# Conformer block on eight cores: the depthwise convolution in 8 phases, its results copied back by channels, the copies issued by GpSimd

**Profiler page.** The page is one execution under the profiler, slowest core; times in us unless marked ns, Lnnn a source line. Parts: engine busy times, 40 slices in busy tenths (PEclk is TensorE's granted clock), DMA queues, the critical chain, the costliest instruction groups (busy, mean ns, idle before and its releaser), DMA issues.

```text
span 3761.3 us, 54895 instructions; the slowest of 8 cores (3756.8 to 3761.3 us)
## 1 busy us (share of the span) xinstructions
PE 3688.6 (98%) x17693; PEld 1763.0 (47%) x18048; DVE 2574.0 (68%) x3336; ACT 1881.0 (50%) x3753; POOL 420.0 (11%) x577
## 2 busy tenths in 40 slices
PE   7999999999999999999999999999999999999998
PEld 3454444544444445444455444545445444454443
DVE  4558765587657976579675596655976579665777
ACT  4546434564554644555454564445645455454544
POOL 1210012100021000210002100021000210003000
PEclk9999999999999999999999999999999999999999
DMA  8683454834753346234576634637358334352342
GB/s 160 130 152 54 71 98 85 152 54 82 149 156 62 54 80 117 71 61 83 109 146 131 122 68 79 104 74 134 58 95 170 121 61 83 66 107 72 62 83 64
DMA packets 114276, 364.88 MB, mean 97 GB/s; under 512 B 12496, under 2 KB 47568, under 8 KB 89680
## 3 DMA queue, kind: packets, MB, share of 16 engines
q0 software_dynamic: 42624, 275.11, 42.1%
q1 hardware_dynamic: 71376, 86.24, 7.7%
HBM read 569.27 MB, written 33.55 MB: 160 GB/s over the span
## 4 chain that ended last, share of the span: by engine, by line
PE 91%; DVE 3%; ACT 2%; issue 2%; DMA 1%; SPq 0%; POOL 0%; DVEq 0%; ACTq 0%; POOLq 0%
PE ps L204 91%; DMA AR<-AR 1%; DVE X L210 1%; DVE H L220 1%; DVE F L210 1%; ACT AR L207 0%; ACT RS L207 0%; ACT SQ L207 0%; DMA AR<-xT 0%; DVE SQ L210 0%; ACT F L207 0%; DVE X L220 0%; DVE AR L210 0%; ACT L207 0%; DVE AR L220 0%
## 5 line engine op out<-in xcount | busy, mean ns | idle before, releaser
L204 PE MATMUL ps<-H,RING 128*128 128x512 bf16 x9526 | 2128.8, 379 | 26.3 <-DVE H L220 14.2
L204 PEld LDWEIGHTS ps<-H,RING 128*128 128x128 bf16 x9728 | 950.8, 98 | 1157.3 <-issue 37.3
L204 PE MATMUL ps<-AR,RING 128*128 128x512 bf16 (+1 forms) x4512 | 982.3, 373 | 5.4
L207 ACT ACTIVATE AR<-ps 128x512 bf16<-128x512 f32 (+2 forms) x1032 | 572.1, 585 | 581.1 <-PE ps L204 577.6
L220 DVE SCALAR_TENSOR_TENSOR F<-AR,VEC,F 128x1024 f32<-128x1024 bf16 (+1 forms) x552 | 682.5, 1236 | 101.8 <-ACT F L207 62.0
L204 PEld LDWEIGHTS ps<-AR,RING 128*128 128x128 bf16 x4608 | 450.8, 98 | 517.6
L207 ACT ACTIVATE SQ<-X 128x512 bf16<-128x512 f32 x384 | 240.9, 630 | 528.0 <-DVE X L210 527.4
L210 DVE TENSOR_TENSOR X<-ps,X 128x512 f32<-128x512 f32 x512 | 342.3, 686 | 234.2 <-PE ps L204 218.3
L229 POOL DMA_DIRECT2D RING<-wst x270 | 144.9, 540 | 2259.2 <-PE ps L204 2223.7
L207 ACT ACTIVATE GB<-F 128x1024 bf16<-128x1024 f32 (+1 forms) x216 | 205.2, 965 | 327.1 <-DVE F L220 327.0
L220 DVE SCALAR_TENSOR_TENSOR H<-X,VEC,RS 128x512 bf16<-128x512 f32 x320 | 229.3, 768 | 103.2 <-ACT RS L207 103.2
(11 more groups left out here) (88 smaller groups left out, 2171.3 us busy)
## 6 DMA issues: line engine op xcount, KB each, us to landing
RING<-wst POOLq DMA_DIRECT2D x166, 1024.0 KB, 12.4
RING<-wst POOLq DMA_DIRECT2D x64, 704.0 KB, 8.6
RING<-wst POOLq DMA_DIRECT2D x32, 768.0 KB, 11.5
AR<-AR SPq DMA_DIRECT2D x256, 64.0 KB, 2.2
X<-xT SPq DMA_DIRECT2D x64, 256.0 KB, 12.0
yT<-X SPq DMA_DIRECT2D x64, 256.0 KB, 4.8
AR<-xT SPq DMA_DIRECT2D x40, 256.0 KB, 12.0
WX<-wst POOLq DMA_DIRECT2D x8, 1280.0 KB, 20.1
```

What stands on the lines that cost most here:

```text
L204: return Counted() if self.h is None else self.h.matmul(out, lhsT=lhsT, rhs=rhs, start=start, stop=stop)
L207: return Counted() if self.h is None else self.h.activation(out=out, in_=in_, func=func, **kw)
```

**Timings so far.**

- time, median of 3: 3763.32 us (3763.31 to 3763.75)
- the profiled execution's own time: 3762.83 us
- its span, slowest core: 3761.3 us
- spans of the 8 cores: 3756.8 to 3761.3 us
- TensorE matmul busy: 3688.6 us (98%)
- TensorE weight load busy: 1763.0 us (47%)
- VectorE, ScalarE, GpSimd busy: 2574.0 (68%), 1881.0 (50%), 420.0 us (11%)
- chain that ended last: TensorE 91%, VectorE 3%, ScalarE 2%
- queue of GpSimd's DMA (q0): 275.11 MB, 42.1% of 16 engines' span
- queue of SyncE's DMA (q1): 86.24 MB, 7.7%

**Computes.**

```python
h = rms_norm(x, mix_norm_g[l])
proj = h @ w_in[l]
a, gl, u_pool, g_conv, g_pool = jnp.split(proj, split_at, axis=-1)   # 512, 512, 512, 1024, 1024
yc = a * jax.nn.sigmoid(gl)
yc = causal_dwconv(yc, conv_dw_w[l]) + conv_dw_b[l]                  # 31 taps, 512 channels
yc = jax.nn.silu(layer_norm(yc, conv_ln_g[l], conv_ln_b[l]))         # mean and variance over the 512 channels
yc = yc @ w_conv_out[l]
# zp: trailing means of u_pool over 2/4/8/16 positions, minus the token
yp = jnp.einsum("bsgc,gcd->bsgd", zp, w_pool_grp[l]).reshape(b, s, d) * pool_scale[l]
merged = jax.nn.sigmoid(g_conv) * yc + jax.nn.sigmoid(g_pool) * yp
x = x + merged @ w_out[l]
# then cross-attention to the memory, and a gated MLP, each with a residual
```

**Change tried.** The convolution takes 16 channels in 8 phases: 32 groups of 128 columns, with 5 taps of matmul each; four groups fill one PSUM bank (`conv_quad`). ScalarE evicts a quad once, as float32, to one of four staging tiles `STG`; 32 DMA copies per pass, issued by GpSimd, bring it back to channels in `YC`. The layer norm is done there by channels: ScalarE makes value and square of each chunk (`ln_tiles`), TensorE sums both (`ln_sum`, two matmuls where one stood), and VectorE centres and scales. The 16 copies after silu are gone; `branches` reads what silu writes. The copies into phases are 32 of 32 KB in place of 16 of 64 KB, still issued by SyncE. GpSimd issues the copies back behind the ring loads of `filled_behind(p, "upb")`.

```diff
-NVL = 212
-NV = 440
-NG = 16
-NTAP = 9
-TWG = NTAP * 4
+NVL = 176
+NV = 368
+NPH = 8
+NC = 128 // NPH
+NG = 32
+NQ = NG // 4
+NB = T // NPH
+NTAP = 5
+NHALO = NTAP - 1
+TWG = NTAP * NPH
 
...
+LN_BEHIND = {2: (0,), 3: (1,), 5: (2,), 8: (3,), 9: (4,), 10: (5,), 11: (6,), 12: (7,)}
...
-        A_ = GLU
-        CV = [arena(8192 + g * 528, 264, BF16) for g in range(NG)]
-        CVA = arena(8192, NG * 264, BF16)
-        YS = [arena(8192 + g * 512, 256, BF16) for g in range(NG)]
-        YCB = [arena(16640 + g * 1024, 256, F32) for g in range(NG)]
-        YCQ = [arena(16640 + q * 4096, 1024, F32) for q in range(4)]
-        UP = [arena(24704 + i * 4160, 1040, F32) for i in range(2)]
+        CV = [arena(8192 + g * 2 * (NB + NHALO), NB + NHALO, BF16) for g in range(NG)]
+        CVA = arena(8192, NG * (NB + NHALO), BF16)
+        STG = [arena(16640 + i * 2048, ST, F32) for i in range(4)]
+        YC = [arena((0, 4096, 24832, 28928)[c], T, F32) for c in range(4)]
+        A_ = [arena(8192 + c * 2048, T, BF16) for c in range(4)]
+        UP = [arena(24832 + i * 4160, 1040, F32) for i in range(2)]
         MG = [arena(16640 + i * 2048, T, BF16) for i in range(8)]
-        ZP = [arena(33024 + c * 2048, T, BF16) for c in range(4)]
-        TW0 = [GBt[:, 4 * T + i * 128 * NTAP:4 * T + (i + 1) * 128 * NTAP] for i in range(3)]
-        TW = [arena(41216, 128 * NTAP, BF16)]
-        TW += [F[i][:, 0:64 * NTAP].bitcast(BF16) for i in range(2)]
+        ZP = [arena(33152 + c * 2048, T, BF16) for c in range(4)]
+        TW = [GBt[:, 4 * T + i * 256 * NTAP:4 * T + (i + 1) * 256 * NTAP] for i in range(3)]
+        TW += [arena(41344, 256 * NTAP, BF16)]
+        TW += [F[i][:, 0:128 * NTAP].bitcast(BF16) for i in range(2)]
+        GATE45 = TW[3]
...
-                held(("lnsum", p))
...
+                def ln_sum(n):
+                    h, c = divmod(n, 4)
+                    pe.wait_ge(act_tiles, ("ys", p, n))
+                    for key, sq in ((("lnmu", p, h), SQB[2 * (n % 2)]), (("lnsq", p, h), SQB[2 * (n % 2) + 1])):
+                        if c == 0:
+                            held(key)
+                            opened(bank_of[key], key, dve_tiles)
+                        mm = pe.matmul(PS[bank_of[key]][:], ONES5[:], sq[:], c == 0, c == 3)
+                    mm.then_inc(*pe_sums.up(("lnsum", p, n)))
+                    if c == 3:
+                        banks.release(bank_of["lnsq", p, h])
+                        banks.release(bank_of["lnmu", p, h])
+                def conv_quad(q):
+                    out = opened_next(("cv", p, q), act_tiles)
+                    for e in range(4):
+                        g = 4 * q + e
+                        tw = TW[g // 2 % 6]
+                        pe.wait_ge(dve_tiles, ("tap", p, g // 2))
+                        pe.wait_ge(pool_tiles, ("halo", p))
+                        pe.wait_ge(cv_full[g], p)
+                        for m in range(NTAP):
+                            col = (g % 2 * NTAP + m) * 128
+                            mm = pe.matmul(out[:, e * NB:(e + 1) * NB], tw[:, col:col + 128], CV[g][:, NHALO - m:NHALO - m + NB], m == 0, m == NTAP - 1)
+                    mm.then_inc(*pe_sums.up(("cv", p, q)))
...
-                    for g in ((0,), (1, 2), (3, 4), (5,))[u]:
...
+                    if u >= 1:
+                        conv_quad(u - 1)
+                for q in range(3, NQ):
+                    conv_quad(q)
+                    gate_half(q - 3)
+                    for n in LN_BEHIND.get(q - 3, ()):
+                        ln_sum(n)
+                for n in range(5, 22):
                     gate_half(n)
-                    if n == 13 and p in (0, 3):
+                    for m in LN_BEHIND.get(n, ()):
+                        ln_sum(m)
+                    if n == 19 and p in (0, 3):
                         held(("memsum", p))
...
-                        for r in range(4):
-                            pe.wait_ge(ac_full[4 * kc + r], p)
-                        rhs = A_[kc].rearrange("p (j n) -> p j n", j=4)[:, :, s * 128:(s + 1) * 128]
+                        pe.wait_ge(act_tiles, ("silu", p, 1, kc))
+                        rhs = A_[kc].rearrange("p (j n) -> p j n", j=NPH)[:, :, s * NB // 2:(s + 1) * NB // 2]
                         mm = pe.matmul(out[:], WX[:, kc * 1024 + i * 128:kc * 1024 + (i + 1) * 128], rhs, kc == 0, kc == 3)
...
-                def conv_group(g):
...
+                def conv_quad(q):
+                    act.wait_ge(pe_sums, ("cv", p, q))
+                    if q >= 4:
+                        for e in range(4):
+                            act.wait_ge(yc_full[4 * (q - 4) + e], p)
+                    act.activation(STG[q % 4], ps(("cv", p, q))[:], AF.Copy).then_inc(*act_tiles.up(("cv", p, q)))
+                def ln_tiles(n):
+                    h, c = divmod(n, 4)
+                    if h == 0:
+                        for r in range(8):
+                            act.wait_ge(yc_full[8 * c + r], p)
+                    if n >= 2:
+                        act.wait_ge(pe_sums, ("lnsum", p, n - 2))
+                    y, bias = half(YC[c], h), vcol(LB + 8 + c)
+                    act.activation(SQB[2 * (n % 2)][:], y, AF.Identity, bias=bias, scale=1.0)
+                    act.activation(SQB[2 * (n % 2) + 1][:], y, AF.Square, bias=bias, scale=1.0).then_inc(*act_tiles.up(("ys", p, n)))
+                def mean_squared(h):
+                    act.wait_ge(pe_sums, ("lnsum", p, 4 * h + 3))
+                    if h == 1 and l == 0 and p > 0:
+                        act.wait_ge(dve_tiles, ("y", p // 2 - 1, 7, 1))
+                    act.activation(half(RSB, h), ps(("lnmu", p, h))[:], AF.Square).then_inc(*act_tiles.up(("musq", p, h)))
 
...
-                    for g in ((0,), (1, 2), (3, 4), (5,))[u]:
-                        conv_group(g)
-                for q in range(5):
-                    conv_group(6 + 2 * q)
-                    conv_group(7 + 2 * q)
-                    gate_sigmoid(q)
+                    if u >= 1:
+                        conv_quad(u - 1)
+                for q in range(3, 8):
+                    conv_quad(q)
+                    if q == 5:
+                        ln_tiles(0)
+                    if q == 6:
+                        ln_tiles(1)
+                    if q == 7:
+                        ln_tiles(2)
+                    gate_sigmoid(q - 3)
                 gate_sigmoid(5)
-
...
+                gate_sigmoid(6)
+                for n in range(7, 12):
+                    ln_tiles(n - 4)
+                    gate_sigmoid(n)
+                    if n == 9:
+                        mean_squared(0)
+                mean_squared(1)
+                for h in range(2):
+                    va = half(RSB, h)
+                    act.wait_ge(dve_tiles, ("lnvar", p, h))
+                    act.activation(va, va, AF.Ln, bias=EPSB[:, 0:1]).then_inc(*act_tiles.up(("lnln", p, h)))
+                for h in range(2):
+                    va = half(RSB, h)
+                    act.wait_ge(act_tiles, ("lnln", p, h))
+                    act.activation(va, va, AF.Exp, scale=-0.5).then_inc(*act_tiles.up(("lnrstd", p, h)))
                 parked = [half(F[0], 0), half(F[0], 1), half(F[1], 0), half(F[1], 1)]
-                for q in range(4):
...
+                if hf == 0:
+                    act.wait_ge(pool_tiles, ("cvh", p))
+                for n in range(8):
+                    h, c = divmod(n, 4)
+                    act.wait_ge(dve_tiles, ("ln", p, h, c))
+                    act.activation(half(A_[c], h), half(YC[c], h), AF.Silu, bias=vcol(LB + 16 + c), scale=vcol(LB + 12 + c)).then_inc(*act_tiles.up(("silu", p, h, c)))
+                    if n % 2:
+                        k, s = gate_at(12 + n // 2)
+                        act.wait_ge(pe_sums, ("gate", p, k, s))
+                        act.activation(parked[n // 2], ps(("gate", p, k, s))[:], AF.Copy).then_inc(*act_tiles.up(("gate", p, k, s)))
+                for n in range(16, 22):
                     gate_sigmoid(n)
-                    if n == 13:
+                    if n == 19:
                         for q in range(4):
-                            k, s = gate_at(6 + q)
+                            k, s = gate_at(12 + q)
                             act.wait_ge(act_tiles, ("gate", p, k, s))
                             act.activation(gate_tile(k, s), parked[q], AF.Sigmoid).then_inc(*act_tiles.up(("unparked", p, q)))
...
-                    tw = tap_tile(p, g)
-                    out = tw.rearrange("p (m i j) -> p m i j", m=NTAP, j=4)
-                    m_ap = MASK.rearrange("p (i j) -> p i j", j=4).unsqueeze(1).to_broadcast([128, NTAP, 32, 4])
-                    tv = TAPt[:, (l * NG + g) * TWG:(l * NG + g + 1) * TWG]
-                    w_ap = tv.rearrange("p (m j) -> p m j", j=4).unsqueeze(2).to_broadcast([128, NTAP, 32, 4])
```

(164 more changed lines are left out.)

88 lines of the change are left out of this document (9 added, 79 removed).

**Predicted.** TensorE was taken to bound the stage, its work and waits counting eight times: 3763 - 29 (matmul work saved) + 96 (waits for copies) + 5 (later layer-norm chain) = 3835 us, range 3760 to 3895.

**After the run.** Change in run time: +4.4%.

The kernel after takes 3927.4 and 3928.0 us, against 3763.3 before: a ratio of 1.0437, 95% interval 1.0412 to 1.0462, or 164 us more. (In some executions the cores of one die ran at a lower clock, with either kernel; they are left out of every comparison here.) The profiled execution took 3927.43 us, and its slowest core spans 3925.9 us, against 3761.3.

A forecast was written before the change was run, and what follows sets the result against it.

The forecast's parts named there:

- the direction: Whole kernel: slower than before, 3835 us against 3763, with chances of 0.79 slower, 0.04 the same and 0.17 faster.
- main mechanism: First layer-norm sum: copies queue behind three 1 MB ring loads and land near 1505; TensorE waits some 12 us per pass.
- The saving in work: TensorE's matmuls: 128-column matmuls at 65 ns save about 3.6 us per pass, 29 us in all (42 saved to 13 lost).
- the size of the loss: TensorE's added waits: 96 us for the first layer-norm sums over eight passes, plus 5 us for the later layer-norm chain.
- The later chain: Later layer-norm chain: fits barely behind the gate chunks, 27.8 us for 16 of them; 5 us allowed in all.
- order inside GpSimd's queue: GpSimd's DMA queue: works in order, so copies issued behind three ring loads land only after them, the first near 1505.
- The way to the other side: Copies back: slip between ring-load packets, land within 3 us, nothing waits; 3734 us. Chance of a faster kernel 0.17.

**Why the direction was right and the size wrong.**

**The main cause.** The copies back to channels ran beside three 1 MB loads of the weight ring and landed only when the loads had. With GpSimd issuing, the first copy was issued at 1562.5 us of one pass and landed at 1581.4, right behind the third load (1580.9); the tiles of the layer norm were late by it, and TensorE waited 116 us in all for them. With the three loads issued behind the copies and nothing else changed, the kernel took 3819 in place of 3927 us: 108 of the 164 us lost. With one load ahead it took 3828 us. Who issued the copies mattered less: with SyncE issuing them it took 3886 us with the loads beside them, and 3831 us with the loads held until all copies had landed.

**The direction and the main mechanism were right.** The prediction said that the copies stand behind three ring loads and land about when the third does, that TensorE then waits at its first layer-norm sum some 12 us per pass, and that this outweighs the saved matmul time. In the pass looked at, the waits ahead of that sum are 4.7 and 9.2 us, 13.9 together, against 12.

**The saving in work was a little larger than forecast.** The prediction took 65 ns for a matmul of 128 columns, as an estimate between 55 and 98. A quad, four groups and 20 matmuls, takes 1.12 us, 56 ns each. So a pass saves 15.8 - 9.0 us in the convolution and pays 1.7 us for the sums, 5 us net, 40 us in all where 29 were forecast. The Trainium skill, page TensorE: Matmul & The Clock Gate, section Back-to-back issue gap, has about 81 ns for such matmuls in a sustained stream and 56 ns for a single one; this trace has 56 ns in the stream, and the measurement decides.

**The step that failed is the size of the loss**, 96 + 5 us forecast. The waits of TensorE that the trace puts down to a releaser rose by 164 us, from 41.6 to 206.1. The kernel lost just as much, so the 40 us of saved work went too: matmuls at the low clock took about as much more. (The busy times of the two pages, 3688.6 and 3708.8 us, hide this, as 355 matmuls of the kernel before have no record.) These terms were missing or short:

- *The clock was not in the sum.* When TensorE stood, first for a tap matrix and then for the copies, its granted clock fell to 1.2 GHz (0.61 on average over 16 us in which it was busy for 5.1), and the work behind each wait ran slowly: 20 matmuls took 2.34 in place of 1.29 us by their records. The mean granted clock of the slowest core's run fell from 0.998 to 0.979. The 40 us are found by subtraction (164.6 us of longer span, less 164.5 of waits, plus 41 of saved work). In the pass looked at, the matmuls behind its three waits took some 7 us more from start to start than the same ones at 2.4 GHz.
- *The wait for tap matrices.* VectorE builds the two of the sixth quad behind the last four pooling steps, and TensorE waits 4.7 to 5.2 us for them in seven of the passes, 37 us in all with the first pass. The prediction looked at no wait for VectorE in this place. As long as the copies are late it is a part of the wait for them: earlier matrices with SyncE issuing and the loads beside gave nothing (3883 and 3889 us against 3886 and 3887), and with the loads behind they gave 13 us, against a single execution. Both waits together, for these matrices and for the tiles, are 153 us, where 96 were forecast.
- *The later chain.* The prediction allowed 5 us for it. In two of the passes TensorE waits 4.1 us behind the gate chunks for ScalarE's squares of the memory, 8.2 us in all, which before it did not.
- *The passes differ.* The prediction took 12 us from a pass of layer 1. For the tiles alone the first pass waited 23.6 us, the others of layer 0 16.2 to 20.0, those of layer 1 6.2 to 13.1. In layer 0 SyncE also moves x in and y out; the loads of x now start beside the later copies, since the 16 copies after silu, behind which they stood, are gone. No run moved these loads alone, but where SyncE issued the copies back, ahead of its loads of x, the four passes of layer 0 waited 42 in place of 77 us for the tiles, and those of layer 1 36 in place of 39.

**One assumption gave the right landing for a reason that is not needed.** The prediction explained the lateness by order inside GpSimd's queue. That order is seen (two loads issued 0.5 us apart landed 7 us apart), but it is not needed: a copy that SyncE issued in its own queue ahead of the third load landed 22.5 us later, just behind that load. In 18 us of that pass in which loads and SyncE's copies ran together, the packets of the loads took 90.4% of the DMA engines' time and SyncE's 10.4%. The Trainium skill, page DMA: Bandwidth & Descriptors, section Queues, rings and completion order, says that a DMA engine takes its queues in turn, a packet at a time, and that the write which reports a DMA as done lands only after every earlier write of that engine, across its queues. The landing behind the last load agrees with the second; how much each of the two contributes no run here shows.

**The way to the other side did not open.** It was that the copies slip between the packets of the ring loads and nothing waits, 3734 us. The first copies landed 18.9 us after their issue and not 3. And even with copies that land in 2.3 us in the median and earlier tap matrices the kernel took 3806 us, 43 us over the one before. Its idle time is 56 us above it (3804.9 - 3676.6 = 128.3 against 72.7; both traces lack some 355 matmuls), and its matmuls are busy for 12 us less, not 40, as the clock still falls in places (0.990 to 0.993). So the late copies are the greater part of the loss but not all of it. What is left lies mostly in layer 0: from the first convolution matmul of a pass to that of the next the first pass took 19.5 us longer than before, the next two of layer 0 6.9 and 7.8, the fourth 3.8, one of layer 1 6.3, and the others as long as before. In the first pass and in that one of layer 1 it is in part the 4.1 us for the squares of the memory. In layer 0 loads of x still run beside the later copies: in 15 us of one pass four copies landed after 9.4 us there, and TensorE waited 4.6 us for the tiles.

**What to carry to other kernels.**

A small copy inside SBUF on which an engine waits within a few us should not be in flight together with large loads on the same DMA engines, whichever engine issues it: in this kernel that made 19 us of 2.3. First place the loads, then count on the 2 us that a copy takes alone. When a change turns one engine's work into a round trip through DMA, price the trip at what else is in flight then, and add to each stall of TensorE the slow matmuls behind it. A wait that seems worth 37 us may be worth nothing until a longer one that ends later has gone: remove the one that ends last first. And before two busy times are subtracted, compare the counts of the records.

**What the runs showed of the hardware.**

- A copy of 64 KB from SBUF to SBUF landed after 2.3 to 2.5 us alone. Issued within a few us of three 1 MB loads, it landed after 17 to 22 us, from either queue.
- Matmuls of 128 columns, each with its own 128x128 weights, went at 56 ns from start to start, although the record of one weight load shows 97 to 120 ns. The load's duration was no lower bound.
- GpSimd's issue of a 64 KB copy took 0.53 us, SyncE's 0.58. With SyncE issuing all copies beside the loads, single issues took 5.7 and 5.8 us in the pass looked at and up to 9.2 us in the run.
